# Alternating two kinds of attention heads and regrouping the output product in a two-layer encoder

## The chip, the cores and the metric

The kernel runs on one core of a Trainium2 chip. Measured is the device time of one launch in microseconds (us). Of the kernel before the change three runs gave 3553.64, 3554.84 and 3558.94 us; the median is 3554.84 us. A profiled execution of the same program stands beside them.

## What is computed

Two layers of an encoder over 512 tokens of width 1024, in float32. Cut to what matters here, a layer of the reference is:

```python
def layer(x, l):
    proj = x @ w_in[l]                       # queries, keys, values of all 16 heads
    # heads 0 to 7, differential: two softmax maps with a shared value, dense over 512 keys
    a = softmax(q2 @ k2 * 32 ** -0.5 + t5_bias)          # a[0], a[1]
    o_diff = rms_norm((a[0] - lam * a[1]) @ v, norm_g) * (1 - lam_init)
    # heads 8 to 15, neighbourhood: one softmax map with a window bias
    o_na = softmax(nq @ nk * 64 ** -0.5 + window_bias) @ nv
    h = concatenate([o_diff, o_na], -1) @ w_out[l]       # (512, 1024) @ (1024, 1024)
    x = layer_norm(alpha * x + h)
    # product-key retrieval: 8 heads, top 16 of 128 keys on two halves, top 16 of the sums,
    # then 16 of 16384 single-neuron experts a head
    sc, ci = top_k(v1[:, None] + v2[None, :], 16)
    idx = i1[ci // 16] * 128 + i2[ci % 16]
    x = layer_norm(alpha * x + experts(x, idx, softmax(sc)))
```

## The kernel before, in words

Each layer runs through blocks of code one after the other: `project` (the input projection), `attend` (both kinds of heads, the output product, the first norm), `route` (query projection and top-k of the retrieval, with the first part of the dense expert work), `gates` and `experts`. Tokens lie in four blocks of 128 queries, called qt. Only `attend` and `route` are changed.

**attend.** The work is a row of 64 units, 16 a block of queries: a unit u is one head for one block. Before the change a block's units are its eight differential heads (0 to 7) and then its eight neighbourhood heads (8 to 15). For each unit every engine has a part. TensorE's `unit(u)` issues the scores of unit u + 2 (`scores`, L718; two maps for a differential head, one for a neighbourhood head, into four banks S), the value product of unit u - 1 (`values`, L740, into the banks O[0] for differential and O[1] for neighbourhood heads), and the turn of unit u (`turn`, L729: four transposes of the probabilities into the single bank Tb). VectorE's `unit(u)` takes the row maxima of unit u while it adds the bias (`maxima`, L632) and then mixes the two maps of unit u - 1 if that is a differential head (`mix`, L642 to L647). ScalarE's `unit(u)` takes the exponentials of unit u (`exps`, L589) and copies the transposed probabilities of unit u - 1 out of Tb (`move`, L598). So the turn of a differential unit u waits for a mix that VectorE does in its unit u + 1; the turn of a neighbourhood unit waits for the exponentials alone. POOL places the query rows of the next block (`place`, L559), two heads at a time.

What belongs to a whole block of queries is cut into pieces, and `with_tails` puts them between units: after `unit(u)` each engine does its share of the piece whose slot is u. A piece of a block stands partly in the block itself and partly under the next block's units. In order of slots, counted from the block's first unit: at 9 VectorE divides the differential outputs by their row sums (L666) and takes their mean squares, at 11 it applies the gain (L679, L681), at 12 TensorE transposes four chunks of the head outputs into the bank Hb (L768) and ScalarE copies them (L612), at 13 and 15 TensorE multiplies these four chunks with each half of the output weights (L782), at 14 and 16 VectorE adds the two results to x (L687), at 17 VectorE divides the neighbourhood outputs, at 18 and 19 they are transposed and copied, at 20 and 22 multiplied, at 21 and 23 added (L693); at 23 the norm's statistics are taken and at 24 the norm is applied (L265, L268). In the last block the pieces after slot 15 run one after the other with no units left; there the last half product goes to the free bank S[0].

**route.** VectorE is given top-k work for eight heads j (`topk`), and between its steps the splits of streamed weights (L918) on which TensorE's products wait; the list SPLITS says behind which step. ScalarE's cast (L874) has to come before each split, and it waits for the product before the last. From the positions found, VectorE computes two index tables (L982 for `ab[:, 0]`, the two lines of L986, L989 for `ab[:, 1]`); each is announced by the semaphore `placed`. POOL subtracts (L1038) a row of indices from each table as soon as that is there, and VectorE picks the least in the next head (`lookup`, L941). Behind the last head VectorE copies (L1003) and subtracts on the way to the gates.

## Time and profile before

| | before |
|---|---|
| median of three runs | 3554.84 us |
| profiled execution | 3560.29 us |
| its span, first to last instruction | 3558.5 us |
| busy in the span | TensorE 93%, VectorE 73%, ScalarE 35%, POOL 27% |
| mean granted clock of TensorE | 0.971 |
| attention of layer 0 / of layer 1 | 179 to 448 us / 1950 to 2219 us, each 269.00 us |
| VectorE busy in these two | 143.78 us / 143.40 us |

The profile names engines PE (TensorE), PEld (its weight loads), DVE (VectorE), ACT (ScalarE), POOL and SP. A line such as L718 is a line of the kernel. "Busy" is the time in which an engine's instructions run; of TensorE, matmuls are pipelined, so one is shown as running while the next has begun, and a float32 matmul is shown as two. In a view of windows a row has the stretch, its length, then busy time with the number of instructions for PE, PEld, DVE, ACT and POOL, the granted clock as a part of 2.4 GHz, the share of the DMA engines and GB/s. In a view of the timeline a row has start and duration in us, the engine, the line, the operation, what it writes and reads, the shapes and how many instructions are merged; in square brackets the idle time ahead of it and what ended that. A view of waits gives the instruction that waited, the one that released it, the sum, the number and the longest wait in us.

### The profile page before, as it was taken

How to read it: one execution, taken by the hardware profiler on the slowest of the kernel's cores; microseconds unless marked ns; L12 is line 12 of the kernel's file. 1: busy time of each engine (PE TensorE's matmuls, PEld its weight loads, DVE VectorE, ACT ScalarE, POOL GpSimd, SP SyncE). 2: the span in 40 equal slices, each digit the busy share in tenths (PEclk: the TensorE clock that was granted, in tenths of full speed). 3: DMA queues.
4: the chain of work that ended last, by engine and by line, in shares of the span. 5: the costliest groups of instructions: out<-in, count | busy, mean ns of one | idle time of the engine just before them, and what ended most of it. 6: DMA issues, size and time to landing. Idle time of an engine off the chain costs nothing. (4 is left out here: it accounts for less than half of the span.)

```text
span 3558.5 us, 49474 instructions
## 1 busy us (share of the span) xinstructions
PE 3312.7 (93%) x17238; PEld 2865.9 (81%) x17238; DVE 2593.9 (73%) x5173; ACT 1229.6 (35%) x1704; POOL 945.1 (27%) x648
## 2 busy tenths in 40 slices
PE   7898889989899999999888998998998999999997
PEld 6855578888899999988677555798998999999886
DVE  2355479988688878878823654799986888787787
ACT  2244333344333333333222443333443333333332
POOL 0121001200155545533302110012001555454332
PEclk9999999999999999999989999999999999999998
DMA  8310033444799989889683000344548999998895
GB/s 256 87 60 1 1 107 118 152 187 189 289 357 342 354 314 340 318 308 356 215 258 86 34 1 11 98 138 135 199 183 313 347 347 347 323 336 320 307 358 206
DMA packets 326376, 773.83 MB, mean 217 GB/s; under 512 B 48686, under 2 KB 203822, under 8 KB 291918
## 3 DMA queue, kind: packets, MB, share of 16 engines
q1 hardware_dynamic: 252494, 503.46, 41.2%
q0 software_dynamic: 73728, 268.47, 20.2%
q8 instruction: 78, 1.28, 0.2%
q14 instruction: 76, 0.62, 0.1%
HBM read 689.02 MB, written 90.70 MB: 219 GB/s over the span
## 5 line engine op out<-in xcount | busy, mean ns | idle before, releaser
L218 PE MATMUL o_bank<-v_hi,w_hi 128*128 128x512 f32 x1536 | 599.6, 390 | 15.5 <-DVE w_lo L1417 15.5
L219 PE MATMUL o_bank<-v_lo,w_hi 128*128 128x512 f32 x1536 | 600.5, 391 | 0.0
L220 PE MATMUL o_bank<-v_hi,w_lo 128*128 128x512 f32 x1536 | 600.3, 391 | 0.0
L155 POOL DMA_INDIRECT g_ring<-in_peer_u,g_idx x256 | 363.5, 1420 | 808.8 <-DVE g_ring L165 753.1
L155 POOL DMA_INDIRECT g_ring<-in_peer_v,g_idx x256 | 370.1, 1446 | 508.1 <-DVE x_sb L173 452.4
L218 PE MATMUL h_bank<-x_hi,ws_hi 128*128 128x384 f32 x1152 | 385.7, 335 | 4.5 <-PEq L1092 4.5
L1402 DVE TENSOR_TENSOR v_lo<-v_raw,v_hi 128x2048 fp32r<-128x2048 f32 x128 | 293.0, 2289 | 129.1 <-ACT v_hi L1343 129.0
L220 PE MATMUL h_bank<-x_hi,ws_lo 128*128 128x384 f32 x1152 | 385.7, 335 | 0.0
L219 PE MATMUL h_bank<-x_lo,ws_hi 128*128 128x384 f32 x1152 | 385.3, 334 | 0.0
L1343 ACT CAST v_hi<-v_raw 128x2048 fp32r<-128x2048 f32 x128 | 245.0, 1914 | 385.0 <-PE o_bank L220 324.2
L173 DVE SCALAR_TENSOR_TENSOR x_sb<-g_ring,g_h,x_sb 128x1024 f32<-128x1024 f32 x256 | 328.3, 1283 | 59.6 <-DMA g_ring<-in_peer_v,g_idx 42.1
L165 DVE SCALAR_TENSOR_TENSOR g_ring<-g_ring,x_sb 128x1024 f32<-128x1024 f32 x256 | 306.4, 1222 | 87.8 <-DMA g_ring<-in_peer_u,g_idx 87.2
L218 PEld LDWEIGHTS o_bank<-v_hi,w_hi 128*128 128x128 f32 x1536 | 289.4, 188 | 74.8 <-issue 16.1
L220 PEld LDWEIGHTS o_bank<-v_hi,w_lo 128*128 128x128 f32 x1536 | 289.3, 188 | 60.8
L219 PEld LDWEIGHTS o_bank<-v_lo,w_hi 128*128 128x128 f32 x1536 | 289.4, 188 | 58.8
L218 PE MATMUL r_bank<-x_hi,ws_hi 128*128 128x384 f32 (+1 forms) x768 | 277.6, 361 | 32.6 <-DVE ws_lo L918 20.4
L220 PE MATMUL r_bank<-x_hi,ws_lo 128*128 128x384 f32 (+1 forms) x768 | 272.0, 354 | 0.0
L219 PE MATMUL r_bank<-x_lo,ws_hi 128*128 128x384 f32 (+1 forms) x768 | 272.0, 354 | 0.0
L1153 DVE TENSOR_SCALAR onehot<-iota,key1T,gateT 128x128 f32<-128x128 f32 x768 | 214.4, 343 | 41.1 <-PE g_bank L1184 28.7
L1184 PE MATMUL g_bank<-onehot 128*128 128x128 f32 x1536 | 210.3, 281 | 30.5 <-DVE onehot L1156 30.5
L1184 PEld LDWEIGHTS g_bank<-onehot 128*128 128x128 f32 x1536 | 201.4, 195 | 39.6 <-DVE onehot L1156 33.4
L218 PEld LDWEIGHTS h_bank<-x_hi,ws_hi 128*128 128x128 f32 x1152 | 216.3, 188 | 7.7 <-issue 5.1
(181 smaller groups left out, 6200.0 us busy)
## 6 DMA issues: line engine op xcount, KB each, us to landing
ws_raw<-in_uT SPq DMA_DIRECT2D x128, 1024.0 KB
v_raw<-in_peer_v SPq DMA_DIRECT2D x128, 1024.0 KB
gates_T<-gate_stage SPq DMA_DIRECT2D x12, 4096.0 KB, 12.9
g_raw<-gates_T SPq DMA_DIRECT2D x128, 384.0 KB
w_raw<-in_w_in SPq DMA_DIRECT2D x24, 1024.0 KB, 9.0
ws_raw<-hidden_T SPq DMA_DIRECT2D x56, 384.0 KB
ws_raw<-in_peer_wq SPq DMA_DIRECT2D x16, 1024.0 KB
hidden_T<-r_hid SPq DMA_DIRECT2D x32, 384.0 KB, 6.0
```

The source lines that it names most:

```text
L155: nc.gpsimd.indirect_dma_start(out=tail.ring[n % RING][:, :], out_offset=None, in_=table.rearrange("l e d -> (l e) d"), in_offset=bass.Ind ...
L165: nc.vector.scalar_tensor_tensor(row, row, 1.0, xt, ALU.mult, ALU.mult, accum_out=tail.h[:, bass.ds(base + j, 1)]).then_inc(tail.used, 1)
L173: nc.vector.scalar_tensor_tensor(xt, tail.ring[j % RING][:, :], tail.h[:, bass.ds(base + j, 1)], xt, ALU.mult, ALU.add).then_inc(tail.used, 1)
L218: nc.tensor.matmul(out, lh, rh, start=start, stop=False)
L219: nc.tensor.matmul(out, lh, rl, start=False, stop=False)
L220: return nc.tensor.matmul(out, ll, rh, start=False, stop=stop)
L1153: nc.vector.tensor_scalar(A[u % 2][:, t, :], iota[:, :], key1[:, bass.ds(col, 1)], gate[:, bass.ds(col, 1)], ALU.is_equal, ALU.mult)
L1184: ins = nc.tensor.matmul(bank[u % 4][:, t * NK:(t + 1) * NK], A[u % 2][:, t, :], B[u % 2][:, t, :], start=True, stop=True)
L1343: nc.scalar.copy(v_hi[k][:, :, :], v_raw[k][:, :, :]).then_inc(v_split, 1)
L1402: nc.vector.tensor_tensor(v_lo[k][:, :, :], v_raw[k][:, :, :], v_hi[k][:, :, :].bitcast(F32), ALU.subtract).then_inc(v_ready, 1)
```

## The change

Four things are edited.

1. The order of heads within a block comes from a list: 0, 1, 8, 2, 9, 3, 10, 4, 11, 5, 12, 6, 13, 7, 14, 15. `head(u)` is the head of unit u, and all engines follow it. (LEAD is 2 for every block.)
2. The pieces have names and slots: `read_diff` 14 (division and mean squares), `read_na` 16, `gain` 16, `turn_na` 17, `turn_diff` 19, `mul_0` to `mul_3` at 20, 21, 25, 26, `add_0` 22, `add_1` 27, `stats` 28, `norm` 29. Turn and ScalarE's copy are in the same slot. All slots from 16 on lie under the next block's units, and for the last block behind its units.
3. The output product accumulates over all eight chunks in Hb, one half of the columns after the other, so each half is added to x once. The half that goes first changes with the block.
4. In `route` VectorE's two lines wait on its own chain, the split of the step "keys" comes ahead of the second table, and only that table raises `placed`, so that POOL's two subtractions both wait for it.

```diff
+def mixed_order(lead):
+    diff, near = list(range(NDH)), list(range(NDH, NH))
+    order, diff = diff[:lead], diff[lead:]
+    while diff:
+        order += [near.pop(0), diff.pop(0)]
+    return order + near
...
+        ORDERS = [mixed_order(LEAD if qt == 0 else 2) for qt in range(TT)]
+        LAST_DIFF = [max(i for i, h in enumerate(o) if h < NDH) for o in ORDERS]
+        PIECES = (("read_diff", 14), ("read_na", 16), ("gain", 16), ("turn_na", 17), ("turn_diff", 19),
+                  ("mul_0", 20), ("mul_1", 21), ("add_0", 22), ("mul_2", 25), ("mul_3", 26), ("add_1", 27),
+                  ("stats", 28), ("norm", 29))
...
         def with_tails(unit, tail):
-            for u in range(UNITS):
-                unit(u)
-                if u % NH >= FIRST_PIECE:
-                    tail(u // NH, u % NH)
-                elif u >= NH:
-                    tail(u // NH - 1, u % NH)
-            unit(UNITS)
-            for p in range(FIRST_PIECE):
-                tail(TT - 1, p)
+            for u in range(UNITS + NH):
+                if u <= UNITS:
+                    unit(u)
+                for qt in range(TT):
+                    for piece, slot in PIECES:
+                        if qt * NH + slot == u:
+                            tail(qt, piece)
...
-                if piece in (1, 9):
-                    i = 0 if piece == 9 else 1
+                if piece in ("read_diff", "read_na"):
+                    i = 0 if piece == "read_diff" else 1
+                    units = NH * qt + (NH if i == 1 else LAST_DIFF[qt] + 1)
                     hs = slice(NDH * i, NDH * (i + 1))
-                    dve.wait_ge(expd, NH * qt + NDH * (i + 1))
+                    dve.wait_ge(expd, units)
                     chain.done(nc.vector.reciprocal(rz[:, hs], z[qt % 2][:, 0, hs]))
                     chain.wait()
-                    dve.wait_ge(summed, NH * qt + NDH * (i + 1))
+                    dve.wait_ge(summed, units)
...
-                if piece in (14, 0):
-                    i = 0 if piece == 14 else 1
-                    dve.wait_ge(hid, PB_USES * qt + i + 1)
-                    xs = x[:, qt, i * 512:(i + 1) * 512]
+                if piece in ("add_0", "add_1"):
+                    i = int(piece == "add_1")
+                    f = half(qt, i)
+                    dve.wait_ge(hid, 2 * qt + i + 1)
+                    xs = x[:, qt, f * 512:(f + 1) * 512]
                     nc.vector.scalar_tensor_tensor(xs, xs, ALPHA, Hb[:, :], ALU.mult, ALU.add).then_inc(x_done, 1)
-                if piece in (5, 7):
-                    i = (piece - 5) // 2
-                    dve.wait_ge(hid, PB_USES * qt + i + 3)
-                    dve.wait_ge(x_done, PB_USES * qt + i + 1)
-                    xs = x[:, qt, i * 512:(i + 1) * 512]
-                    nc.vector.tensor_tensor(xs, xs, out_bank(qt, 1, i)[:, :], ALU.add).then_inc(x_done, 1)
...
+                if piece in ("mul_0", "mul_1", "mul_2", "mul_3"):
+                    i, part = divmod(int(piece[-1]), 2)
...
                     if i == 0:
+                        pe.wait_ge(cat_moved, 2 * qt + 2)
                     else:
+                        pe.wait_ge(x_done, 2 * qt + 1)
+                    for c in range(4 * part, 4 * part + 4):
+                        ins = nc.tensor.matmul(Hb[:, :], catT[:, c, :], wo[:, c, half(qt, i) * 512:(half(qt, i) + 1) * 512],
+                                               start=(c == 0), stop=(c == DC - 1))
+                    if part == 1:
+                        ins.then_inc(hid, 1)
...
-                nc.vector.scalar_tensor_tensor(ab[:, 0, :, :], shf[:, 1, :, :], -12.0 * RANK, shf[:, 0, :, :],
-                                               ALU.add, ALU.max).then_inc(placed, 1)
-                dve.wait_ge(placed, 2 * j + 1)
+                chain.done(nc.vector.scalar_tensor_tensor(ab[:, 0, :, :], shf[:, 1, :, :], -12.0 * RANK,
+                                                          shf[:, 0, :, :], ALU.add, ALU.max))
+                chain.wait()
                 for f in range(2):
                     chain.done(nc.vector.scalar_tensor_tensor(lin[:, f, :, :], ab[:, 0, :, :], -16.0 + 12.0 * f,
                                                               shf[:, 2, :, :], ALU.mult, ALU.add))
+                after("keys")
                 chain.wait()
                 nc.vector.scalar_tensor_tensor(ab[:, 1, :, :], lin[:, 1, :, :], -48.0 * RANK, lin[:, 0, :, :],
                                                ALU.add, ALU.max).then_inc(placed, 1)
-                after("keys")
...
-                    pool.wait_ge(placed, 2 * j + f + 1)
+                    pool.wait_ge(placed, j + 1)
```

The order of instructions at the places that matter, by line, operation and what is waited for. S are scores, Tb and O the banks of turned probabilities and of value products, heads_out the heads' outputs; a maximum is a row ISA of probs with one of rowmax.

VectorE, from slot 16 to slot 18 of the first block, before:

```order
L687 SCALAR_TENSOR_TENSOR x_sb<-x_sb,Hb 128x512 [waits a_hid]
L632 ISA probs,rowmax<-S,t_toeplitz 128x512 [waits a_scored,a_turned]
L632 ISA rowmax 128x1
L632 ISA probs,rowmax<-S,t_toeplitz 128x512 [waits a_scored]
L632 ISA rowmax 128x1
L642 RECIPROCAL map_factor<-rowsum 128x1 [waits a_expd]
L644 SCALAR_TENSOR_TENSOR map_factor<-map_factor,lam_work,rowsum 128x1 [waits a_dve]
L647 SCALAR_TENSOR_TENSOR probs<-probs,map_factor 128x512 [waits a_dve]
L663 RECIPROCAL rowsum_inv<-rowsum 128x8 [waits a_expd]
L666 TENSOR_TENSOR heads_out<-O,rowsum_inv 128x512 [waits a_summed,a_dve]
L632 ISA probs,rowmax<-S,t_toeplitz 128x512 [waits a_scored,a_turned]
L632 ISA rowmax 128x1
```

VectorE, slot 16 and unit 17 of the first block, now:

```order
L682 RECIPROCAL rowsum_inv<-rowsum 128x8 [waits a_expd]
L685 TENSOR_TENSOR heads_out<-O,rowsum_inv 128x512 [waits a_summed,a_dve]
L698 TENSOR_TENSOR heads_out<-heads_out,heads_ms 128x512 [waits a_pow_done]
L700 TENSOR_TENSOR heads_out<-heads_out,diff_g 128x512 [waits a_dve]
L650 ISA probs,rowmax<-S,t_toeplitz 128x512 [waits a_scored,a_turned]
L650 ISA rowmax 128x1
L650 ISA probs,rowmax<-S,t_toeplitz 128x512 [waits a_scored]
L650 ISA rowmax 128x1
L660 RECIPROCAL map_factor<-rowsum 128x1 [waits a_expd]
L662 SCALAR_TENSOR_TENSOR map_factor<-map_factor,lam_work,rowsum 128x1 [waits a_dve]
L665 SCALAR_TENSOR_TENSOR probs<-probs,map_factor 128x512 [waits a_dve]
```

The division of the neighbourhood outputs stood behind the mix of unit 16 (the three rows of map_factor); now it stands ahead of it, with the two gain multiplications.

TensorE, unit 16 of the first block and the first scores behind it, before:

```order
L718 MATMUL S<-dkT,q_diff_rows 128x512 [waits a_maxed,a_placed]
L718 MATMUL S<-dkT,q_diff_rows 128x512 [waits a_maxed]
L740 MATMUL O<-nv,probsT 128x64 [waits a_moved]
L740 MATMUL O<-nv,probsT 128x64 x3
L729 MATMUL Tb<-ident,probs 128x128 [waits a_moved,a_mixed]
L729 MATMUL Tb<-ident,probs 128x128 x3
L718 MATMUL S<-dkT,q_diff_rows 128x512 [waits a_maxed] x2
```

TensorE, the same unit, now:

```order
L732 MATMUL S<-nkT,q_na_rows 128x512 [waits a_maxed,a_placed]
L754 MATMUL O<-nv,probsT 128x64 [waits a_moved]
L754 MATMUL O<-nv,probsT 128x64 x3
L743 MATMUL Tb<-ident,probs 128x128 [waits a_moved,a_mixed]
L743 MATMUL Tb<-ident,probs 128x128 x3
L732 MATMUL S<-dkT,q_diff_rows 128x512 [waits a_maxed,a_placed]
L732 MATMUL S<-dkT,q_diff_rows 128x512 [waits a_maxed]
```

The value product of unit 15 and the turn of unit 16 follow each other in both; the scores ahead of them are now of one map.

VectorE, the end of a head's top-k in routing, before:

```order
L982 SCALAR_TENSOR_TENSOR best_ab_f<-best_shifted_f 128x64 [waits r_dve]
L986 SCALAR_TENSOR_TENSOR best_lines<-best_ab_f,best_shifted_f 128x64 [waits r_placed]
L986 SCALAR_TENSOR_TENSOR best_lines<-best_ab_f,best_shifted_f 128x64
L989 SCALAR_TENSOR_TENSOR best_ab_f<-best_lines 128x64 [waits r_dve]
L918 TENSOR_TENSOR ws_lo<-ws_raw,ws_hi 128x2048 [waits ws_hi_done]
L924 MAX half_vals<-key_scores 128x8 [waits r_s_moved]
```

VectorE, the same place, now:

```order
L994 SCALAR_TENSOR_TENSOR best_ab_f<-best_shifted_f 128x64 [waits r_dve]
L998 SCALAR_TENSOR_TENSOR best_lines<-best_ab_f,best_shifted_f 128x64 [waits r_dve]
L998 SCALAR_TENSOR_TENSOR best_lines<-best_ab_f,best_shifted_f 128x64
L930 TENSOR_TENSOR ws_lo<-ws_raw,ws_hi 128x2048 [waits ws_hi_done]
L1002 SCALAR_TENSOR_TENSOR best_ab_f<-best_lines 128x64 [waits r_dve]
L936 MAX half_vals<-key_scores 128x8 [waits r_s_moved]
```

The weight split has gone ahead of the second index table.

## Rows read from the trace of the kernel before

**Rows 1.** Windows, the attention stage of layer 0
```profile
179.00:448.00 269.00, 239.75 (x1120) 151.82 (x1120) 143.78 (x364) 112.08 (x264) 36.22 (x40) 0.96 0.05 20
```

**Rows 2.** Waits of TensorE, 179 to 450 us: total us, times, longest
```profile
PE Tb L729 <- DVE probs L647: 13.3, 10, 2.9
PE O L740 <- ACT probsT L598: 8.2, 9, 1.4
...
PE Hb L768 <- DVE heads_out L666: 0.9, 1, 0.9
PE Hb L782 <- ACT heads_outT L612: 0.7, 1, 0.7
```

**Rows 3.** Timeline, TensorE, two differential heads of block 0
```profile
187.34 1.88 PE L718 MATMUL S<-dkT,q_diff_rows 128*128 128x512 f32 x4
189.06 1.00 PE L740 MATMUL O<-dv,probsT 128*128 128x64 f32 x8
189.90 0.61 PE L729 MATMUL Tb<-ident,probs 128*128 128x128 f32 x4
190.34 1.88 PE L718 MATMUL S<-dkT,q_diff_rows 128*128 128x512 f32 x4
```

**Rows 4.** Timeline, maxima and mix on VectorE and the turn behind them
```profile
239.73 0.68 DVE L632 CUSTOM_DVE_ANT_0 probs<-S,t_toeplitz 128x512 f32<-128x512 f32 x1
...
240.95 0.16 DVE L642 RECIPROCAL map_factor<-rowsum 128x1 f32<-128x1 f32 x1
...
242.20 0.66 PE L729 MATMUL Tb<-ident,probs 128*128 128x128 f32 x4
```

**Rows 5.** Timeline, the read of the differential outputs in block 0
```profile
207.65 1.08 PE L740 MATMUL O<-dv,probsT 128*128 128x64 f32 x8
...
208.84 0.69 DVE L666 TENSOR_TENSOR heads_out<-O,rowsum_inv 128x512 f32<-128x512 f32 x1 [2.29 <-PE O L740]
...
211.13 0.69 DVE L632 CUSTOM_DVE_ANT_0 probs<-S,na_toeplitz 128x512 f32<-128x512 f32 x1
...
212.59 0.56 ACT L598 COPY probsT<-Tb 128x512 f32<-128x512 f32 x1
...
212.96 1.10 DVE L679 TENSOR_TENSOR heads_out<-heads_out,heads_ms 128x512 f32<-128x512 f32 x1 [0.52 <-POOL heads_ms L572]
...
213.20 1.10 PE L740 MATMUL O<-nv,probsT 128*128 128x64 f32 x8 [0.94 <-ACT probsT L598]
```

**Rows 6.** Timeline, the value product behind a turn of head outputs
```profile
221.50 1.10 PE L740 MATMUL O<-nv,probsT 128*128 128x64 f32 x8 [1.00 <-ACT probsT L598]
```

**Rows 7.** Timeline, addition, statistics and norm of block 0
```profile
265.90 0.69 DVE L693 TENSOR_TENSOR x_sb<-x_sb,Hb 128x512 f32<-128x512 f32 x1 [4.19 <-PE Hb L782]
...
268.37 0.69 DVE L632 CUSTOM_DVE_ANT_0 probs<-S,na_toeplitz 128x512 f32<-128x512 f32 x1
...
270.32 1.28 DVE L265 SCALAR_TENSOR_TENSOR x_sb<-x_sb,bn_mv,ln_params 128x1024 f32<-128x1024 f32 x1
...
270.46 1.12 PE L729 MATMUL Tb<-ident,probs 128*128 128x128 f32 x4 [2.90 <-DVE probs L647]
```

**Rows 8.** Windows, behind that norm, and one head of routing
```profile
268.00:286.00 18.00, 15.11 (x79) 11.20 (x80) 12.79 (x28) 6.96 (x16) 3.97 (x5) 0.81 0.00 1
...
618.90:646.75 27.85, 25.53 (x146) 24.89 (x145) 27.44 (x113) 8.31 (x10) 5.90 (x2) 1.00 0.49 156
```

**Rows 9.** Timeline of routing, in head 5 and behind the last head
```profile
645.39 1.89 ACT L874 CAST ws_hi<-ws_raw 128x2048 fp32r<-128x2048 f32 x1
...
646.75 2.10 DVE L986 SCALAR_TENSOR_TENSOR best_lines<-best_ab_f,best_shifted_f 128x64 f32<-128x64 f32 x2
...
646.80 1.98 POOL L1038 TENSOR_TENSOR place_off<-half_idx_f,best_ab_f 128x1024 f32<-128x1024 f32 x1 [21.54 <-DVE best_ab_f L982]
...
706.94 1.92 DVE L1003 COPY gate_sum<-best_vals 128x32 f32<-128x32 f32 x1
```

**Rows 10.** One tile, key_scores: count, ns min/median/max, first and last start us
```profile
L924 DVE MAX8 half_vals<-key_scores x128: 270/276/297, 481.1 to 2452.0; 128x8 f32<-128x128 f32 x128
```

More of the change, by code:

```diff
@@ L520, in attend, with head, half @@
         block = ctx.enter_context(nc.Block("attend"))
-        FIRST_PIECE = NDH + 1
-        PB_USES = 4
-        def out_bank(qt, kind, i):
-            return S[0] if (qt, kind, i) == (TT - 1, 1, 1) else Hb
+        LEAD = 4 if False else 2
+        ORDERS = [mixed_order(LEAD if qt == 0 else 2) for qt in range(TT)]
[3 more added lines that the diff above has]
+                  ("stats", 28), ("norm", 29))
+        def head(u):
+            return ORDERS[u // NH][u % NH]
         def is_diff(u):
-            return u % NH < NDH
+            return head(u) < NDH
         def maps(u):
-            return 2 if is_diff(u) else 1, u // NH * (2 * NDH + NNH) + u % NH + min(u % NH, NDH)
+            before = u // NH * (2 * NDH + NNH)
+            return 2 if is_diff(u) else 1, before + sum(2 if h < NDH else 1 for h in ORDERS[u // NH][:u % NH])
+        def half(qt, i):
+            return (qt + i) % 2
         def with_tails(unit, tail):
-            for u in range(UNITS):
-                unit(u)
-                if u % NH >= FIRST_PIECE:
-                    tail(u // NH, u % NH)
-                elif u >= NH:
-                    tail(u // NH - 1, u % NH)
-            unit(UNITS)
-            for p in range(FIRST_PIECE):
-                tail(TT - 1, p)
+            for u in range(UNITS + NH):
[5 more added lines that the diff above has]
+                            tail(qt, piece)
         @block.sync
@@ L563, in unit @@
             def unit(u):
-                if u % 2 == 1 and u + NH < UNITS:
+                if u + NH < UNITS and head(u) % 2 == 1:
                     n, before = maps(u)
                     pool.wait_ge(scored, before + n)
-                    place(u // NH + 1, u % NH // 2)
+                    place(u // NH + 1, head(u) // 2)
             def tail(qt, piece):
-                if piece == 9:
+                if piece == "read_diff":
                     pool.wait_ge(pow_asked, 2 * qt + 1)
@@ L577, in tail @@
                                             ALU.pow).then_inc(pow_done, 1)
-            for g in range(NH // 2):
-                place(0, g)
+            for u in range(NH):
+                if head(u) % 2 == 1:
+                    place(0, head(u) // 2)
             with_tails(unit, tail)
@@ L590, in exps @@
                                                bias=mx[u % PB][:, k:k + 1],
-                                               accum_out=z[u // NH % 2][:, k, u % NH:u % NH + 1])
+                                               accum_out=z[u // NH % 2][:, k, head(u):head(u) + 1])
                 ins.then_inc(expd, 1)
@@ L606, in tail @@
             def tail(qt, piece):
[L607 to L609 removed]
+                if piece in ("turn_na", "turn_diff"):
+                    i = 0 if piece == "turn_diff" else 1
+                    act.wait_ge(cat_turned, 2 * qt + (2 - i))
                     if qt >= 1:
[L611 removed]
+                        act.wait_ge(hid, 2 * qt)
                     nc.scalar.copy(catT[:, 4 * i:4 * i + 4, :].rearrange("p a b -> p (a b)"),
@@ L620, in maxima @@
             def maxima(u):
-                qt, h = u // NH, u % NH
+                qt, h = u // NH, head(u)
                 n, before = maps(u)
@@ L640, in mix @@
                 dve.wait_ge(expd, u + 1)
-                zz, h = z[u // NH % 2], u % NH
+                zz, h = z[u // NH % 2], head(u)
                 chain.done(nc.vector.reciprocal(cf[:, 0:1], zz[:, 1, h:h + 1]))
@@ L676, in tail @@
                                             ALU.add).then_inc(pow_asked, 1)
-                if piece == 11:
+                if piece == "gain":
                     dve.wait_ge(pow_done, 2 * qt + 1)
@@ L705, in scores @@
             def scores(u):
-                qt, h = u // NH, u % NH
+                qt, h = u // NH, head(u)
                 n, before = maps(u)
-                if u % 2 == 0:
-                    pe.wait_ge(placed, u // 2 + 1)
+                if h % 2 == 0:
+                    pe.wait_ge(placed, qt * (NH // 2) + sum(g % 2 for g in ORDERS[qt][:ORDERS[qt].index(h + 1) + 1]))
                 for k in range(n):
@@ L722, in turn @@
                 if is_diff(u):
-                    pe.wait_ge(mixed, NDH * (u // NH) + u % NH + 1)
+                    pe.wait_ge(mixed, NDH * (u // NH) + head(u) + 1)
                 else:
@@ L733, in values @@
             def values(u):
-                h = u % NH
+                h = head(u)
                 pe.wait_ge(moved, u + 1)
```

35 lines of the change are left out of this document (10 added, 25 removed).

## The prediction

> **What bounds the kernel now.** I read the page's busy shares first: TensorE is busy for 93% of the span, so only what makes TensorE wait or run slower counts. The diff touches two stages of each layer, attention and routing, so I then read the stretches of these alone. In attention TensorE is busy 239.75 of 269.00 us while VectorE has 143.78 [rows 1]; that stage is TensorE's, and its loss is waiting and clock. The waits of TensorE in it [rows 2] are short in number: 13.3 us for VectorE's mixed maps (10 times, longest 2.9), 8.2 us for ScalarE's copies of transposed probabilities (9 times), 0.9 and 0.7 us at the end; 23.1 us in 21 waits. A matmul's shown end lies some 0.15 us after the next could start (the value products are shown with 1.00 us, and the next instruction starts 0.84 us after them [rows 3]), so start to start these waits are 26 us a layer. In routing it is the other way round: VectorE has 27.44 of 27.85 us of a head [rows 8], and TensorE waits for its weight splits.
>
> Prices on TensorE, start to start [rows 3]: a differential head's scores 1.72, values 0.84, a turn 0.44, so 3.00; a neighbourhood head has one map, 0.86 + 0.84 + 0.44 = 2.14. On VectorE a row maximum is 0.61, a mix 1.25 until TensorE's turn starts, two maxima and a mix 2.47 [rows 4].
>
> **The change, part by part.** TensorE's work is the same: 32 heads of each kind a layer, 16 half products, 8 turns of head outputs. VectorE loses eight additions of about 0.6 us a layer, but it is idle for 125 of 269 us [rows 1]; they are worth nothing by themselves. Alternation as such also: a pair costs 5.14 in either order. POOL places query rows in the new order, each 16 units ahead of its use; nothing. So the result hangs on which wait ends last where work is inserted. I follow one transition between blocks of queries, with slot numbers of the new list.
>
> *Reading the differential outputs (slot 14).* VectorE waits there for the value product of unit 13, which TensorE issues in its own unit 14; before, it waited one unit further back. From the end of that product the chain is in the rows of the old read: product at 207.65, end 208.49; division at 208.84 (+0.35), next maximum at 211.13 (+2.64), copy of probabilities at 212.59 (+4.10), next value product at 213.20 (+4.71) [rows 5]. Beside it TensorE had 3.44 us of work before and waited 1.1; now it has one turn and one pair of scores, 2.16, and waits 2.55. Three blocks: 7.65 us. In the last block no scores are left, 4.71 - 0.44 = 4.27.
>
> *Reading the neighbourhood outputs, with the gain (slot 16).* This is the largest term. VectorE waits for the value product of unit 15, issued in TensorE's unit 16 directly before the turn of unit 16; and this turn, of a differential head, needs the mix that VectorE does in unit 17, behind the read. Nothing else stands in TensorE's queue, so all of the chain is idle time: 0.35 to the division, 0.6 for it, 1.1 for the first gain multiplication [rows 5], 0.6 for the second of the same shape, then two maxima and a mix, 2.47 [rows 4]: 5.1 us, three times a layer, 15.3. POOL's power is done by then. Before, the read stood one slot later, behind the mix.
>
> *Turns of head outputs (slots 17 and 19).* Transposes and ScalarE's copy are in the same slot, with a neighbourhood head next. The old one of that form shows 1.00 us of wait [rows 6], 1.17 start to start, once a block; now it is twice at each of three transitions, 7.0 against 4.7. The old second one had its copy a slot later and no wait.
>
> *Product and additions (slots 20 to 27).* The addition of slot 22 is followed by a neighbourhood head, whose turn needs no mix, and by my chain no wait follows. The old ones stood before differential turns and made most of the 13.3 us.
>
> *Norm (slots 28, 29).* From the end of the last product: 0.2 and the addition 0.6, a maximum 0.6, a mix 1.1, statistics (old: addition to next maximum 265.90 to 268.37, so 2.5 less the addition's and its gap's 0.8) 1.7, two maxima 1.2, the two normalizing passes 2.5 (1.28 each [rows 7]), a maximum 0.6, mix to turn 1.25: 9.8 us until the turn of unit 29. TensorE has 3.00 + 2.14 + 0.86 + 0.84 = 6.84 in that time: 2.9 us of waits, 8.8 a layer. The old norm cost 2.90 in one wait [rows 7].
>
> *End of the stage.* Nothing covers any more: 4.27 (above), 0.86 for the next copy, and after the last value product division, gain, turn, copy (1.1 + 1.3 + 0.8) and 0.95 while the one bank is read between the halves: 9.3 us, against old waits of some 3.5. *Start:* one map fewer is scored ahead of the first turn, 0.8.
>
> Sum of waits: 7.65 + 15.3 + 7.0 + 8.8 + 9.3 + 0.8 = 48.9 against 26.1: **+22.8 us a layer**.
>
> *Clock.* After the old wait of 2.90 us the granted clock over 268 to 286 us is 0.81 [rows 8]: 2 x 0.19 x 18 = 6.8 us at 1.2 GHz. Over the stage 0.96 [rows 1] is some 21 us, the start included; half of that less what was waiting anyway is about 7.5 us a layer, one drop at each transition and at the end. Now each transition has a wait of 5.1 and two of 2 us close ahead of it. I take two drops of 2 us for each and 2.5 at the end, 14.5: **+7.0**. Bounds: one drop of 1.6 and 1.6 at the end, -1.3; three of 1.6 and 3.6 at the end, +10.5.
>
> *Routing.* VectorE's second line instruction waits behind POOL's subtraction: the two take 2.10 us, POOL's 1.98 starts 0.05 us after the first [rows 9]; two small ones alone would be about 0.36. Now POOL starts after both: 1.74 saved a head. The weight split comes directly behind, and ScalarE's cast for it ends at 647.28 [rows 9] where the split could now start at 646.75 + 0.36 = 647.1, so some 0.4 is given back: 1.3. Heads 3 to 7 are VectorE's; for the last, below. TensorE's need is some 25 us of the 27.85 [rows 8], so 26.55 is still above it. POOL's two subtractions now run beside VectorE's maxima, which take 270 to 297 ns whatever POOL does [rows 10].
> In the last head the next instruction is a small copy, and it shows 1.92 us while POOL's second subtraction ends [rows 9]; with two subtractions ahead, copy and the subtraction behind it end about 0.9 later. The Trainium skill, SBUF — State Buffer, "Who interferes with whom", says that a VectorE instruction with two SBUF inputs, or a copy in its two-port mode, and a GpSimd one that reads SBUF exclude each other for the whole instruction, whoever starts first. Both rows agree; by that rule alone the last head loses up to two subtractions, 4 us, and routing would gain 1 us a layer instead.
> I take 4 x 1.3 - 0.2 - 0.9 = **-4.2 us a layer**; bounds 0 and five times 1.74, -8.7.
>
> Sum: 22.8 + 7.0 - 4.2 = 25.6 a layer, 51 for both. The sum is made against the profiled execution's 3560.29 us; the median of the runs, 3554.84, is 5 lower, and a difference carries over: **3606 us**.
>
> **The rivals.** *Faster: the last value product is covered.* If something else stood between it and the turn of unit 16 (place: slot 16; price 5.1 us), and the read of slot 14 cost the old 1.1, waits would be 48.9 - 15.3 - 4.4 = 29.2; without long waits the clock would lose 2 instead of 7.5; with routing that is 3.1 - 5.5 - 4.2 = -6.6 a layer, 3542 us. It decides once that turn waits less than about 1 us. For it: old waits of 13.3 us for mixed maps do go. Against: the orders of both engines show nothing in between.
> *Clock stays low through the transition.* Three waits of 2 to 5 us within some 25 us; three drops of 2.6 us each and 3.6 at the end, 27 us against 7.5: +12 a layer over my sum, 3630 us. For it: 0.81 after a single wait [rows 8]. The Trainium skill, TensorE: Matmul & The Clock Gate, "HAM oscillation — how this bites in real kernels", tells of bursts between waits that start slow every time; by that rule it is this case. Against: the old stage recovered after each.
> *Cheap clock, rich routing.* One drop per transition and all of 1.74 in routing: 22.8 - 1.3 - 8.7 = 12.8 a layer, 3580 us.
> *It doesn't do what it says.* The product over eight chunks saves VectorE's additions alone; were nothing of waits changed, only routing would show, 3546 us. The waits by slots are against it.
>
> **How the numbers follow.** About 0.2% (7 us) is what a measurement of this kernel can tell from no change. My sum 0.58, low clock 0.20, cheap clock 0.12, together slower 0.90; covered product and no effect on waits 0.07 faster; in between 0.03. The range takes in the bounds of clock and routing, 3578 to 3630.
>
> **What would show it.** Attention's stretch grows from 269 to about 299 us a layer. Six waits of near 5 us of TensorE's turn for the mix, two of 4 us for a copy at the end; granted clock under 0.9 around each transition. In routing the two line instructions fall to about 0.4 us, a head to about 26.5 us, POOL's subtractions come in pairs. I am wrong if TensorE's longest wait in attention stays under 3 us, or if attention doesn't grow.

## The result and the profile after

| | before | after |
|---|---|---|
| median of the runs | 3554.78 us | 3605.49 us (3598.09 to 3605.84, four runs) |
| profiled execution, its span | 3560.29, 3558.5 us | 3605.22, 3603.4 us |
| mean granted clock of TensorE | 0.971 | 0.962 |

The change makes the kernel 1.3% slower: ratio 1.0132, 95% interval 1.0119 to 1.0144. The forecast was 3606 us. The two profiled executions differ by 44.9 us, the medians by 50.7, because the profiled execution before lies 5 us above its median and the one after at its median.

Where the time went is read from the stages of a layer, each taken from its first TensorE instruction in the trace to that of the next stage (layer 0 / layer 1, us):

| stage | before | after | difference |
|---|---|---|---|
| attention | 268.7 / 268.7 | 302.5 / 303.4 | +33.8 / +34.7 |
| routing | 272.2 / 272.2 | 264.7 / 265.9 | -7.5 / -6.3 |
| gates | 209.0 / 208.9 | 204.3 / 204.6 | -4.7 / -4.3 |

Together these are +45.7 us; the two spans differ by 44.9, so all else changed by less than 1 us. The gates' code is the same in both kernels; that row has a part of its own below.

The windows view of the changed kernel, attention of layer 0 and pieces of it, answers to [rows 1]:

```profile
179.00:477.00 298.00, 254.42 (x1120) 157.54 (x1120) 133.92 (x350) 110.78 (x264) 33.77 (x39) 0.90 0.05 18
...
225.00:255.00 30.00, 21.45 (x100) 14.42 (x100) 15.22 (x43) 13.11 (x32) 4.90 (x5) 0.83 0.00 1
435.00:465.00 30.00, 20.44 (x72) 13.65 (x72) 10.28 (x22) 6.42 (x14) 1.95 (x2) 0.60 0.00 1
440.00:464.00 24.00, 16.49 (x51) 11.23 (x52) 5.38 (x12) 3.62 (x7) 1.66 (x1) 0.50 0.00 0
```

TensorE ran the same 1120 instructions, in 254.42 busy us instead of 239.75, at a lower clock (0.90 instead of 0.96). The rest of the growth is waiting. The waits of TensorE over 179 to 475 us, as in [rows 2]:

```profile
PE Tb L743 <- DVE probs L665: 20.3, 7, 4.5
PE O L754 <- ACT probsT L616: 13.3, 15, 3.6
PE S L732 <- DVE rowmax L650: 5.5, 3, 1.8
...
PE Hb L782 <- DVE heads_out L685: 0.9, 1, 0.9
PE Hb L793 <- DVE x_sb L707: 0.8, 1, 0.8
PE Hb L782 <- ACT heads_outT L630: 0.8, 1, 0.8
PE Hb L793 <- ACT heads_outT L630: 0.7, 1, 0.7
```

That is 42.3 us in 29 waits, against 23.1 in 21; the wait left out, 2.0 us for the first query rows, is the same in both kernels. The timeline of the first transition, TensorE and VectorE, shows the two new ones:

```profile
226.93 1.12 PE L732 MATMUL S<-dkT,q_diff_rows 128*128 128x512 f32 x2 [1.85 <-DVE rowmax L650]
...
232.14 1.00 PE L754 MATMUL O<-nv,probsT 128*128 128x64 f32 x8
233.25 0.69 DVE L685 TENSOR_TENSOR heads_out<-O,rowsum_inv 128x512 f32<-128x512 f32 x1 [5.04 <-PE O L754]
233.86 0.68 DVE L698 TENSOR_TENSOR heads_out<-heads_out,heads_ms 128x512 f32<-128x512 f32 x1
234.57 0.69 DVE L700 TENSOR_TENSOR heads_out<-heads_out,diff_g 128x512 f32<-128x512 f32 x1
235.18 0.68 DVE L650 CUSTOM_DVE_ANT_0 probs<-S,t_toeplitz 128x512 f32<-128x512 f32 x1
...
236.85 0.75 DVE L665 SCALAR_TENSOR_TENSOR probs<-probs,map_factor 128x512 f32<-128x512 f32 x1
...
237.66 1.11 PE L743 MATMUL Tb<-ident,probs 128*128 128x128 f32 x4 [4.51 <-DVE probs L665]
```

This is slot 16. VectorE sat idle for 5.04 us until TensorE's value product was there, then did division, both gain multiplications, two maxima and the mix, and TensorE waited 4.51 us for the end of that: each engine waits for the other in turn. In the kernel before, the turn of the same unit waited 0.56 us:

```profile
239.03 0.66 PE L729 MATMUL Tb<-ident,probs 128*128 128x128 f32 x4 [0.56 <-DVE probs L647]
```

The end of the stage is a third place, on TensorE's timeline:

```profile
448.48 1.97 PE L754 MATMUL O<-nv,probsT 128*128 128x64 f32 x8 [3.62 <-ACT probsT L616]
...
454.80 1.11 PE L782 MATMUL Hb<-ident,heads_out 128*128 128x128 f32 x4 [0.85 <-DVE heads_out L685]
456.68 1.09 PE L782 MATMUL Hb<-ident,heads_out 128*128 128x128 f32 x4 [0.77 <-ACT heads_outT L630]
458.44 9.88 PE L793 MATMUL Hb<-w_out_sb,heads_outT 128*128 128x512 f32 x16 [0.67 <-ACT heads_outT L630]
469.10 7.13 PE L793 MATMUL Hb<-w_out_sb,heads_outT 128*128 128x512 f32 x16 [0.78 <-DVE x_sb L707]
```

The two half products are the same work; the first takes 9.88 us, since the clock still stands low behind the waits, the second 7.13.

In routing, the changed place in head 5 and behind the last head, VectorE and POOL, answers to [rows 9]:

```profile
651.58 0.36 DVE L998 SCALAR_TENSOR_TENSOR best_lines<-best_ab_f,best_shifted_f 128x64 f32<-128x64 f32 x2
652.13 2.29 DVE L930 TENSOR_TENSOR ws_lo<-ws_raw,ws_hi 128x2048 fp32r<-128x2048 f32 x1 [0.20 <-ACT ws_hi L886]
...
733.33 0.19 DVE L1015 COPY gate_sum<-best_vals 128x32 f32<-128x32 f32 x1
733.49 4.28 POOL L1050 TENSOR_TENSOR place_off<-half_idx_f,best_ab_f 128x1024 f32<-128x1024 f32 x2 [22.43 <-DVE best_ab_f L1002]
733.55 2.43 DVE L1017 TENSOR_TENSOR best_vals<-best_vals,gate_sum 128x512 f32<-128x512 f32 x1
```

The two lines take 0.36 us instead of 2.10, and the split behind them waits 0.20 for ScalarE's cast.

### The profile page after: what moved, and what is told of

It is laid out like the page before. It is cut to its first block and busy times, and to the rows that moved or that the text cites. A ratio compares the mean times of both kernels' runs of the same rounds, so it can differ in the third digit from the quotient of the medians.

```text
span 3603.4 us, 49442 instructions
## 1 busy us (share of the span) xinstructions
PE 3338.2 (93%) x17238; PEld 2876.6 (80%) x17238; DVE 2555.1 (71%) x5157; ACT 1226.4 (34%) x1704; POOL 925.2 (26%) x648
```

## The experiments

Times are medians. The stages are those of layer 0, by the same reading as in the table above, from one profiled execution of each kernel. Three kernels with the same attention code (the change, the change with old routing, the change with VectorE padded) show 302.5, 299.7 and 299.6 us for it, so a difference of 3 us in that column alone says little.

| kernel | us | ratio to before, 95% | attention | routing | gates |
|---|---|---|---|---|---|
| before + routing edit | 3539.63 | 0.9944 (0.9931 to 0.9958) | 267.8 | 264.9 | 207.9 |
| change with old routing | 3622.48 | 1.0185 (1.0169 to 1.0200) | 299.7 | 273.5 | 204.3 |
| change, read_na 17 | 3563.71 | 1.0016 (1.0007 to 1.0025) | 281.4 | 264.9 | 204.2 |
| change, read_diff 15 | 3583.10 | 1.0069 (1.0053 to 1.0084) | 292.0 | 264.8 | 204.3 |
| change, gain 17 | 3590.41 | 1.0094 (1.0077 to 1.0110) | 295.9 | 265.9 | 204.7 |
| change, both reads later | 3570.17 | 1.0038 (1.0025 to 1.0050) | 285.1 | 264.5 | 204.4 |
| change, old order of heads | 3561.71 | 1.0019 (1.0008 to 1.0029) | 281.7 | 264.7 | 204.2 |
| spread pieces, alternating | 3529.27 | 0.9924 (0.9907 to 0.9940) | 264.1 | 264.8 | 204.4 |
| spread pieces, old order | 3486.56 | 0.9801 (0.9785 to 0.9817) | 244.4 | 264.7 | 204.4 |
| the same, early pieces | 3525.73 | 0.9918 (0.9900 to 0.9937) | 264.6 | 264.6 | 204.1 |
| the same, earlier still | 3486.49 | 0.9802 (0.9786 to 0.9818) | 244.8 | 264.6 | 204.0 |
| change, VectorE padded | 3604.06 | 1.0143 (1.0124 to 1.0161) | 299.6 | 265.8 | 205.3 |

**The two halves of the change.** Either part alone: the kernel before with part 4 of the change, and the change with the old lines of `route`.

```diff
-    nc.vector.scalar_tensor_tensor(ab[:, 0, :, :], ...).then_inc(placed, 1)
-    dve.wait_ge(placed, 2 * j + 1)
+    chain.done(nc.vector.scalar_tensor_tensor(ab[:, 0, :, :], ...))
+    chain.wait()
...
-    pool.wait_ge(placed, 2 * j + f + 1)
+    pool.wait_ge(placed, j + 1)
```

> The kernel before with the routing part of the change alone. The slots theory (attention loses by the places of its reads, routing gains apart from it) expects the 6 to 7.5 us a layer that the trace of the changed kernel shows from the first transpose of routing to the first product of the gates (272.2 before, 264.7 and 265.9 after): 3540 to 3543 us. The rival that routing is only faster because attention ends at another moment expects 3555 us. If the 4.5 us a layer that the gates stage lost as well come with routing, 3531 us.

> The changed kernel with the routing of before. If the two parts add, the attention stage is 302 to 303 us a layer as with both parts, routing 272 us again, and the time is 3605 plus 12 to 15, 3617 to 3620 us. If routing's gain belongs to the new attention, 3605 us.

3539.63 and 3622.48 us, 16.7 less and 66.1 more than the kernel before beside them (3556.37); together +49.4, close to the change's 50.7. No effect of one part on the other shows beyond the spread of the runs (3613.29 to 3627.27 us in the second). So routing gains by itself, and what the change loses is in attention.

**The two reads, one slot later each.**

```diff
-("read_na", 16)
+("read_na", 17)
```

> The changed kernel with one number changed: the division of the neighbourhood outputs at slot 17 in place of 16, behind the mix of unit 16. Slots theory: the wait of 4.5 us of the turn of unit 16 goes at all three transitions of a layer, with the clock drop behind it (1.6 to 2.6 us): 6 x (5.1 + 2) = 43 us less, 3555 to 3570 us. Rival, alternation itself costs: the wait moves to the next turn and the time stays within 10 us of 3605. Rival, the single bank of the output product: no change at all.

```diff
-("read_diff", 14)
+("read_diff", 15)
```

> The changed kernel with one number changed: the division of the differential outputs at slot 15 in place of 14. Slots theory: the wait of 2.55 us start to start behind the value product of unit 13 falls to about 1.1 or less, four times a layer (from 4.3 to about 1.5 in the last block): 2 x (3 x 1.5 + 2.8) = 15 us less and up to 10 more by the clock, 3580 to 3592 us; but the mean squares then come closer to the read at slot 16, which may give some of it back. Rival: no change, since the read at slot 16 ends last in each transition anyway: within 5 us of 3605.

41.8 and 22.4 us less than the change, both in the range that the slots theory expected. One slot of one piece takes back most of what the change cost: with the read of the neighbourhood outputs at 17, the waits of 4.51 us at the turn of unit 16 are gone in the first two transitions, and one of 0.62 stands in the third. What is left of TensorE's waits for mixed maps, 20.3 us in 7 before this move, is

```profile
PE Tb L743 <- DVE probs L665: 7.4, 5, 2.0
```

In the kernel with the read of the differential outputs at 15 the waits for a row maximum (5.5 us in 3) are gone.

**The gain alone, and both reads.**

```diff
-("gain", 16)
+("gain", 17)
```

> The changed kernel with the gain one slot later (17), the read of the neighbourhood outputs left at 16. Theory (each instruction ahead of the mix lengthens the chain by its own time): the two gain multiplications, 1.7 us, leave the chain of the turn of unit 16, so that its wait falls from 4.5 to about 2.8 us, three times a layer; 5 us a layer, 3595 us, and 3585 if a drop of the clock goes too. Rival (the wait is the read's alone, the gain lies beside something): the time stays at 3605. Rival (the gain is now late for the turn of the head outputs of slot 19): a new wait there, 3600 or more.

```diff
-("read_diff", 14), ("read_na", 16)
+("read_diff", 15), ("read_na", 17)
```

> The changed kernel with both reads one slot later (15 and 17). Theory (two separate chains): the two gains of the single moves add, 41.8 + 22.4 = 64 us less than 3605, about 3541 us, 3541 to 3555 if both had freed the same part of the clock's loss. No wait of 4 us is left in the middle of attention, and its stretch is 268 to 276 us a layer. Rival (one chain that runs through both slots): no better than the better single move, 3564. Rival (what costs is the single bank for the product, with its halves one after the other): the stretch stays over 280 us.

With the gain later the time is 3590.41 us, and the turn's wait is

```profile
234.07 1.12 PE L743 MATMUL Tb<-ident,probs 128*128 128x128 f32 x4 [3.19 <-DVE probs L665]
```

That is 1.3 less (1.7 was expected), as the two multiplications take (0.71 and 0.61 us from start to start above), so the chain is what its instructions add up to. But both reads together gave 3570.17 us, not the 3541 of the sum, and even 6 more than the better one alone: the theory of two separate chains fell. The timeline of that kernel shows why:

```profile
224.25 0.69 DVE L685 TENSOR_TENSOR heads_out<-O,rowsum_inv 128x512 f32<-128x512 f32 x1 [3.07 <-PE O L754]
...
226.67 1.66 POOL L589 TENSOR_TENSOR heads_ms<-heads_ms,minus_half 128x8 f32<-128x8 f32 x1 [5.75 <-DVE heads_ms L694]
228.31 1.04 POOL L576 TENSOR_TENSOR q_diff_rows<-dqT,row_quarters 128x512 f32<-128x512 f32 x1
228.37 1.53 DVE L698 TENSOR_TENSOR heads_out<-heads_out,heads_ms 128x512 f32<-128x512 f32 x1 [0.52 <-POOL heads_ms L589]
...
233.01 1.12 PE L743 MATMUL Tb<-ident,probs 128*128 128x128 f32 x4 [2.59 <-DVE probs L665]
```

The read at 15 brings POOL's power so close to the gain at 16 that VectorE waits 0.52 us for it, and then multiplies beside POOL's placing, 1.53 us instead of 0.68. The same turn of unit 16 waits again, now behind this chain. Counted from the first TensorE instruction of the stage, the read starts at 44.3 us and the gain at 48.4 us here and in the kernel with only the neighbourhood read moved, where the read stands at 14: VectorE's chain begins with the value product of unit 13 and has not become earlier. Only the place where TensorE meets it has moved, from slot 14 (1.85 and 0.19 us) to behind it (0.83 and 2.59 us). Reads, power and gain are one chain. The stretch stays over 280 us here, which was the sign of the third rival, the single bank of the product; but the waits at that bank are under 1 us each, and kernels with the same form of product follow below with 264.1 and 244.4 us.

**The order of heads alone.** The change with the old order and all slots kept.

```diff
-ORDERS = [mixed_order(LEAD if qt == 0 else 2) for qt in range(TT)]
+ORDERS = [list(range(NH)) for qt in range(TT)]
```

> The changed kernel with the old order of heads alone; all pieces stay in the slots of the change. Theory (two costs: the alternation, which puts the last differential head at unit 13 and so the read of slot 14 right behind its value product, and brings differential turns to the norm's slots; and the slot 16, which costs in any order): the waits of slot 14 and of the norm go, the three of 4.5 us at the turn of unit 16 stay; attention falls from 302.5 to some 280 to 286 us a layer, 3560 to 3573 us. Rival (in a row of neighbourhood heads VectorE is ahead, so that the chain of slot 16 is covered too): no wait over 2 us, attention under 270 us, under 3540 us. Rival (the order is worth nothing, the slots are all): above 3595 us.

3561.71 us, attention 281.7, as the theory of two costs expected. At these slots the alternation is worth 20.8 of the 33.8 us that attention lost; the other 13.0 are paid in the old order too, by the slots with the new form of the product:

```profile
235.09 1.12 PE L743 MATMUL Tb<-ident,probs 128*128 128x128 f32 x4 [4.51 <-DVE probs L665]
...
266.06 0.66 PE L743 MATMUL Tb<-ident,probs 128*128 128x128 f32 x4 [1.42 <-DVE probs L665]
```

The first is slot 16 again, to the hundredth. The second, 1.42 us, is the addition of slot 22 in front of a differential turn, which alternation does avoid.

**Pieces spread out, in either order.**

```diff
-PIECES = (("read_diff", 14), ("read_na", 16), ("gain", 16), ("turn_na", 17), ("turn_diff", 19),
-          ("mul_0", 20), ("mul_1", 21), ("add_0", 22), ... ("add_1", 27), ("stats", 28), ("norm", 29))
+PIECES = (("read_diff", 15), ("gain", 16), ("read_na", 17), ("turn_diff", 18), ("copy_diff", 19),
+          ("turn_na", 20), ("copy_na", 21), ("mul_0", 22), ("mul_1", 23), ("add_0", 24), ("mul_2", 25),
+          ("mul_3", 26), ("add_1", 28), ("stats", 28), ("norm_0", 30), ("norm_1", 32))
```

The lines that take a turn and its copy apart, and the norm's two passes, with the waits that go with them, are left out of this cut; the second kernel differs from the first in the order alone.

> The changed kernel with its pieces spread out: read of the differential outputs 15, gain 16, read of the others 17, each turn of head outputs with ScalarE's copy one slot later (18/19, 20/21), product 22, 23, 25, 26, additions 24 and 28, the norm's two passes apart at 30 and 32. Theory (slots decide, alternation leaves room for every piece behind a neighbourhood head): waits of TensorE in attention fall from 41 to some 10 us a layer, the clock is near 1.0 outside of start and end, attention takes 250 to 260 us a layer, 3495 to 3515 us in all, less than both kernels. Rival (the form of the product costs by itself): not under 3540.

> The kernel of the spread pieces, with the old order of heads (eight differential, then eight neighbourhood heads) and nothing else changed. Theory (the slots made the result, the alternation little): within 15 us of the spread kernel with alternating heads. Rival (alternation is worth something of its own, since in a row of differential heads VectorE has only some 0.5 us a head to spare for a piece and each piece makes the next mix late): 20 to 60 us above it, with waits of TensorE for the mix at slots 17 and 24.

With alternating heads 3529.27 us, better than both kernels but 14 over the range expected. With the old order 3486.56, 43 us better still: the expectation that alternation gives room for the pieces was wrong, and so was that of a small effect; the order costs 20 us a layer at these slots. The waits of TensorE in attention, alternating first:

```profile
PE Tb L747 <- DVE probs L665: 9.3, 4, 3.2
...
PE O L758 <- ACT probsT L616: 4.5, 6, 0.8
PE Hb L786 <- DVE heads_out L700: 2.2, 1, 2.2
```

and with the old order:

```profile
PE O L758 <- ACT probsT L616: 2.0, 3, 0.7
...
PE Tb L747 <- DVE probs L665: 1.7, 4, 0.9
```

Most of what is left in the first are the waits at the turn of unit 16 (2.60, 3.19, 2.35 us). In the old order the last differential product lies far back (unit 7 instead of 13), so that the read at 15 finds it done, where VectorE waited 3.06 us for it with alternating heads; the gain behind it still waits 0.52 us for POOL's power, but then takes 0.69 us instead of 1.53. And ahead of the turn of unit 16 stand scores of two maps, not of one. Which of these counts for how much was not taken apart.

**Early pieces.** Spread pieces, old order, with the differential outputs' pieces under their own block; then once more with read and gain a slot earlier and the norm's power on semaphores of its own.

```diff
-("read_diff", 15), ("gain", 16), ("turn_diff", 18), ("copy_diff", 19), ("turn_na", 20), ("copy_na", 21)
+("read_diff", 10), ("gain", 12), ("turn_diff", 13), ("copy_diff", 14), ("turn_na", 18), ("copy_na", 19)
...
-("read_diff", 10), ("gain", 12)
+("read_diff", 9), ("gain", 11)
```

> The kernel of the spread pieces with the old order of heads, and the pieces of the differential outputs moved under the neighbourhood heads of their own block (read 10, gain 12, turn 13, copy 14; the turn and copy of the others at 18 and 19). Theory (what is left of the waits lies at the end of the stage, where the gain, a turn and a copy of the last block stand bare): attention falls from 244.3 to some 239 to 242 us a layer, 3475 to 3482 us. Rival (the early pieces meet additions and statistics of the block before, at slots 28 to 30, which are the same units, and make TensorE wait there): no gain or up to 10 us slower, 3487 to 3497.

> The kernel before this one (blocked heads, early pieces) with the differential read at 9 and the gain at 11, ahead of the addition and the statistics of the block before (slot 28, the same unit as 12), and with two semaphores of their own for the norm's power on POOL, so that the gain's power no longer waits behind the norm's. Theory (the three waits of 4.3 us of the copied probabilities came from the gain standing behind addition, statistics and POOL's second power): these waits go, and with the shorter end of the stage attention falls from 264.6 to 239 to 243 us a layer, under the 244.3 us of the spread pieces with blocked heads, 3474 to 3484 us in all. Rival (it is the early turn itself, which puts a second copy on ScalarE between two short neighbourhood heads): one wait of 2 to 4 us a block stays, attention over 250 us, 3500 us or more.

The first lost 39 us, far outside what both theory and rival expected; the rival had the place right, not the size. Its timeline:

```profile
273.46 0.15 DVE L260 TENSOR_SCALAR ln_rs<-bn_mv 128x1 f32<-128x1 f32 x1
273.70 1.65 POOL L589 TENSOR_TENSOR heads_ms<-heads_ms,minus_half 128x8 f32<-128x8 f32 x1 [20.03 <-DVE ln_rs L260]
...
276.47 1.09 DVE L698 TENSOR_TENSOR heads_out<-heads_out,heads_ms 128x512 f32<-128x512 f32 x1 [2.85 <-POOL ln_rs L593]
```

POOL's power for the gain waited for the norm's statistics of the block before, since both are counted on one semaphore, and VectorE then waited 2.85 us for POOL; TensorE's value product behind that waited 4.27 us, in two transitions, and 3.00 in the third. Slots and counts both order work. The second edit took these waits away, as expected, but gave 3486.49 us, no better than without early pieces; that part of the expectation failed. The end is shorter, but by 1.1 us only (from the last value product to routing 27.0 us instead of 28.1, in the traces of the two), and a new wait under the neighbourhood heads,

```profile
214.00 1.10 PE L759 MATMUL O<-nv,probsT 128*128 128x64 f32 x8 [0.94 <-ACT probsT L617]
```

together with a turn in the second transition that waits 0.89 us instead of 0.31, lets that last product come 1.5 us later than without early pieces, counted from the stage's start.

**The gates.** The change with eight small instructions more on VectorE.

```diff
+for i in range(8):
+    nc.vector.memset(pad[:, i:i + 1], 0.0)
```

> The changed kernel with eight small VectorE instructions (a column of a tile that nobody reads is set to zero) put ahead of attention's first unit, so that VectorE's program has as many instructions ahead of the gates' loop as before the change (1807 in all instead of 1799). They themselves cost under 1 us a layer, and TensorE waits there for POOL. Theory (the 4.5 us that the gates lost a layer come from where VectorE's code lies, through a pause of 1.86 us without any wait that the kernel before shows in that loop): the pause is back, the gates take 208 to 209 us a layer, 3613 to 3615 us in all. Rival (they come from something that attention leaves behind, in buffers or in the state of the streams): the gates stay at 204.3 us, 3605 to 3607 us.

Neither: the gates take 205.3 us, 1.0 more than without, not 209. The pause that the kernel before shows in VectorE's loop

```profile
857.20 0.86 DVE L1153 TENSOR_SCALAR onehot<-iota,key1T,gateT 128x128 f32<-128x128 f32 x3 [1.86 <-issue]
```

has come back at another place and shorter:

```profile
880.19 1.11 DVE L1168 TENSOR_SCALAR onehot<-iota,key1T,gateT 128x128 f32<-128x128 f32 x4 [0.53 <-issue]
```

The change itself has none there; the kernel before with the routing edit alone has the same pause as the kernel before (1.9 us) and takes 207.9 us. So the number of VectorE's instructions ahead of the loop goes with whether and where such a pause appears, in one profile of each kernel. That it is the same pause, and that it is all of the 4.5 us, was not shown: the cause of the faster gates stays open.

## Why the prediction came out right, step by step

The sign and the places held; the sum held partly because errors cancelled, and that the medians agree to 0.5 us is luck. In layer 0 the stages make 33.8 - 7.5 - 4.7 = +21.6 us, predicted 25.6; in layer 1 24.1. Between the two profiled executions the whole difference is 44.9 us, against 51 forecast from the one before; the rest of the agreement comes from where each profiled execution lay against its median.

- *Slot 16.* Predicted 5.1 us, found 4.51, or 4.66 from start to start, three times a layer. The overestimate is the gain: [rows 5] show 1.10 us for its first multiplication, and in that trace POOL was placing query rows beside it; alone it takes 0.68.
- *Slot 14.* Predicted 2.55, found 1.85 and 0.19, with the starts 2.3; the wait came at the scores, which wait for a row maximum, and not at the value product: the same chain, met one instruction earlier.
- *Turns at 17 and 19.* 1.00 us six times, as taken from [rows 6]. *Norm.* 0.57 and 1.96, so 2.8 from start to start; predicted 2.9. *Start.* 1.12 instead of 0.26; predicted 0.8 more. *End.* From 3.62 to the last 0.78 there are six waits, 7.4 us and some 8.3 from start to start; predicted 9.3.
- *Waits in sum.* 42.3 and 29 times 0.15 is 46.7, against 26.3 before by the same reading: +20.4, predicted +22.8.
- *Clock: the term that was mis-sized.* Attention grew by 33.8, so the clock took 13.4, beyond the upper bound of 10.5, where I had +7.0. TensorE's busy time says the same: 14.67 us more for the same 1120 instructions, less 0.15 for each of eight more waits, is 13.5. "2.5 at the end" failed: over 440 to 464 us the clock is 0.50, the lower level of 1.2 GHz, and in 16.49 of these 24 us TensorE was busy, with work of half that time at full clock; that is some 8 us by itself. Of [rows 8] I had taken the cost of one drop behind one wait; at the end there are eight waits in the 30 us from 435, and the clock came back only within the first half product. The transitions cost about the 12 us set down for them: an estimate from windows of 3 us, half of TensorE's busy time at the lower level, gives 5.5, 5.7 and 1.5 us, the norm's waits included.
- *The rival of the low clock.* It had 27 us a layer for the clock where I had 14.5; with the 7.5 taken for before, 13.4 more make 20.9, about halfway. Behind each of the three waits of 4.51 us the clock stood at 0.50 or 0.51 (236 to 242, 311 to 317, 386 to 389 us), and at the end all the time; but behind the waits of 1.00 us in the transitions it stayed at 1.00 (245 to 255 us), and between transitions it was 1.00 (255 to 285 us). The Trainium skill, TensorE: Matmul & The Clock Gate, "HAM oscillation — how this bites in real kernels", tells of bursts between waits that start slow every time. This case agrees with it behind the long waits and at the end, and not behind every wait.
- *Routing.* Predicted -4.2, found -7.5 and -6.3, within the bounds. From head 4 to head 8 a head takes 26.28 us instead of 27.85 (591.05 to 702.46 before, 625.28 to 730.42 now, over four), 1.57 and not 1.3, as the split waits 0.20 and not 0.4. And the 0.9 lost behind the last head isn't there: from that head's lines to the gates 16.4 us now, 17.9 before.
- *The last head.* The copy had started (733.33) before POOL's pair (733.49) and took 0.19; the subtraction behind it, VectorE with two SBUF inputs, took 2.43 instead of 0.69 in the kernel before. By its length it waited for one of POOL's two (4.28 us together), not both. The Trainium skill, SBUF — State Buffer, "Who interferes with whom", tells of an exclusion that lasts one instruction, and this row agrees; the two subtractions that I let it cost at most were too many.
- *Gates.* Not in the sum at all; -4.7 and -4.3.

So +20.4 of waits, +13.4 of clock, -7.5, -4.7 came out where +22.8, +7.0, -4.2, 0 stood: 6.4 us too little for the clock were more than set off by 2.4 of waits, 3.3 of routing and 4.7 of gates, so that layer 0 came out 4.0 under the forecast.

The rival on the faster side named the term that decides, slot 16, but no run put something between the last value product and the turn of unit 16. With the read behind the mix instead, that turn waits 0.62 us at most, and the time falls to 3563.71. With the read of slot 14 moved as well, which was the rival's second condition, it is 3570.17 and not the rival's 3542, as VectorE's chain was not shorter. With the pieces spread and the old order it is 3486.56, 71 us under the kernel before that ran beside it (3557.84). So the parts of this change that lie well are the routing and, once the pieces stand apart, the later slots with the product over all chunks (these two were not taken apart). What costs is slot 16 and the late differential read that comes with the alternation, as the single moves show, and, by the trace alone, the bare end.

## What to carry to other kernels

A piece of work put between two heads is priced by what stands in the other engine's queue between the product it reads and the next instruction that waits for this engine: if that is nothing, all of its chain is idle time, and one slot later may cost nothing. Savings of single moves need not add up where their chains share an engine or a semaphore (here 41.8 and 22.4 us alone, 35.3 together); so move them together in one run before adding. Where a stage ends in several short waits in a row, count the low clock over the whole end, not per wait (here some 8 us, where 2.5 were set down).

## What the runs showed that was not expected

- A stage with unchanged code became 4.5 us a layer faster. It goes with the attention edit (204.0 to 204.7 us in every kernel with it but the padded one; 209.0 and 207.9 without), not with the routing edit.
- The same multiplication on VectorE takes 0.68 us alone, 1.10 beside a POOL placement of 0.61, 1.53 beside one of 1.04. A price read from one row may hold a neighbour's work.
- The order of the heads, which by unit prices costs nothing (5.14 us a pair either way), is worth 20 us a layer, both at the slots of the change and with the pieces spread. The traces point to where the last product of a kind falls; that reason was not tested by itself.
